# Normalised rows stored by the mixer epilogues, scale and shift moved into columns

### What does this kernel compute?

```python
xp = layer_norm(ALPHA * xp + mp[2] * op, ln_mix_g[l], ln_mix_b[l])      # the mixer epilogue
fp = expert_choice_moe(modulate(xp, mp[3], mp[4]), router_w[l], ...)    # modulate: x * (1 + scale) + shift
xp = layer_norm(ALPHA * xp + mp[5] * fp, ln_ffn_g[l], ln_ffn_b[l])

def expert_choice_moe(x, router_w, w1, w3, w2):
    aff = jax.nn.softmax((x @ router_w).astype(jnp.float32), axis=-1)
    gate, idx = lax.top_k(jnp.swapaxes(aff, 1, 2), cap)                 # 256 tokens for each expert
    xg = jax.vmap(lambda xb, ib: xb[ib])(x, idx)
    hid = jax.nn.silu(xg @ w1) * (xg @ w3)                              # each expert: 1024 -> 2048 -> 1024
    yg = (hid @ w2) * gate
```

### What does the change do?

The stored rows are now the normalised ones alone. The product of norm gain and modulation scale (`mixA`) and the joint shift (`mixB`) are made once as columns, one value per feature. The router's weights are multiplied by `mixA`, and a row of logit biases `lgb` is made from `mixB`; the gathered rows get `mixA` and `mixB` as ScalarE's scale and bias where they are evicted. `xres` is no longer normalised in place in the epilogue: the mean and the reciprocal deviation are kept in `fm`, and `finish_norm` applies them. Five broadcast row loads of a layer are gone. The ring of weight slots begins elsewhere, three pieces fewer are turned to bfloat16 for layer 1, and the first expert weights are issued at other places.

```diff
-NHALF = (18, 31)
+NHALF = (18, 28)
-        moe_pieces(0, (0, 1, 4, 5, 2, 3, 6, 7))
+        moe_pieces(0, (4, 5, 0, 1, 2, 3, 6, 7))
-        moe_pieces(1, (0, 1, 4, 5, 2, 3, 6, 7))
+        moe_pieces(1, (5, 0, 1, 4, 2, 3, 6, 7))
...
+        def pe_modcols(e):
+            e.wait_ge(mr_add, 1)
+            for j in range(4):
+                mm = e.transpose(ps[5][:, 64 + 12 * j:76 + 12 * j], rowb[:, j * 128:(j + 1) * 128], identf[0:12, 0:12])
+            mm.then_inc(mc_tr, 1)
+        def dve_modcols(e, dv):
...
+            for l in range(2):
...
+                e.scalar_tensor_tensor(out=mixA[:, l], in0=s4, scalar=1.0, in1=gc, op0=ALU.add, op1=ALU.mult).then_inc(dv.sem, dv.up())
+                e.scalar_tensor_tensor(out=mixB[:, l], in0=s4, scalar=1.0, in1=bc, op0=ALU.add, op1=ALU.mult).then_inc(dv.sem, dv.up())
+                e.wait_ge(dv.sem, dv.n)
+                e.tensor_tensor(out=mixB[:, l], in0=mixB[:, l], in1=s3, op=ALU.add).then_inc(dv.sem, dv.up())
+                e.tensor_tensor(out=rw[:, l], in0=rwf[:, l], in1=mixA[:, l].unsqueeze(2).to_broadcast([P, 8, NE]), op=ALU.mult).then_inc(mix_ok, 1)
+                e.wait_ge(dv.sem, dv.n)
+                e.tensor_tensor(out=rwB[:, l], in0=rwf[:, l], in1=mixB[:, l].unsqueeze(2).to_broadcast([P, 8, NE]), op=ALU.mult).then_inc(mix_ok, 1)
+        def pe_logit_bias(e):
+            e.wait_ge(mix_ok, 4)
+            e.wait_ge(const_ok, NCONST + 2)
+            for l in range(2):
+                for kc in range(KC):
+                    mm = e.matmul(ps[0][:, 256 + NE * l:272 + NE * l], onesf, rwB[:, l, kc, :], start=kc == 0, stop=kc == KC - 1)
+            mm.then_inc(lgb_mm, 1)
...
         def act_epilogue(e, l):
...
-                    e.activation(out=xres[:, tc, :], in_=xres[:, tc, :], func=AF.Identity, bias=s[:, 5:6], scale=s[:, 4:5]).then_inc(ep_xn, 1)
+                    e.activation(out=xm_tok[:, tc, :], in_=xres[:, tc, :], func=AF.Identity, bias=s[:, 5:6], scale=fm[:, 0, tc:tc + 1]).then_inc(xm_ok, 1)
...
-        def dve_rows(e, dv, rows):
-            e.scalar_tensor_tensor(out=rows['lnb'], in0=rows['s4p'], scalar=1.0, in1=rows['lnb'], op0=ALU.add, op1=ALU.mult).then_inc(dv.sem, dv.up())
...
         def dve_epilogue(e, dv, l):
...
-                    e.reciprocal(out=s[:, 4:5], in_=s[:, 6:7]).then_inc(dv.sem, dv.up())
+                    e.reciprocal(out=rstd, in_=s[:, 6:7]).then_inc(dv.sem, dv.up())
+                    e.tensor_scalar(out=fm[:, 1, t - 1:t], in0=s[:, 2:3], scalar1=32.0, scalar2=None, op0=ALU.mult).then_inc(dv.sem, dv.up())
...
-                if t >= 2:
-                    tc = t - 2
-                    e.wait_ge(ep_xn, NT * l + tc + 1)
-                    e.tensor_tensor(out=xg_t[tc % 2], in0=xres[:, tc, :], in1=rows['s4p'], op=ALU.mult).then_inc(dv.sem, dv.up())
-                    e.wait_ge(dv.sem, dv.n)
-                    e.tensor_tensor(out=xm_tok[:, tc, :], in0=xg_t[tc % 2], in1=rows['s3'], op=ALU.add).then_inc(xm_ok, 1)
...
             def evict_xg(e_):
...
-                    e.activation(out=xgT[e_ % 2][:, 4 * (b - 6):4 * (b - 5), :], in_=psb(b).rearrange("p (a b) -> p a b", b=256),
-                                 func=AF.Copy).then_inc(msem['gev'], 1)
+                    for dc in range(4 * (b - 6), 4 * (b - 5)):
+                        ins = e.activation(out=xgT[e_ % 2][:, dc, :], in_=psb(b)[:, (dc % 4) * 256:(dc % 4 + 1) * 256], func=AF.Identity,
+                                           bias=mixB[:, l, dc:dc + 1], scale=mixA[:, l, dc:dc + 1])
+                    ins.then_inc(msem['gev'], 1)
...
-            for k, n in (('g2', 48), ('s4p', 48), ('ln', 64), ('s3', 32)):
-                e.wait_ge(row_ld[k], n)
-            dve_rows(e, dv, rows1)
-            dve_epilogue(e, dv, 1, rows1)
+            e.wait_ge(row_ld['g2'], 48)
+            dve_epilogue(e, dv, 1)
...
+            step(e.tensor_tensor(out=lgs, in0=lg_ps, in1=lgb[:, l].unsqueeze(1).to_broadcast([P, 16, NE]), op=ALU.add))
...
             def finish_norm(tc):
                 xs = xres[:, tc, :]
-                step(e.scalar_tensor_tensor(out=xs, in0=xs, scalar=ALPHA, in1=xr_g, op0=ALU.mult, op1=ALU.mult))
-                e.scalar_tensor_tensor(out=xs, in0=xr_b, scalar=ALPHA, in1=xs, op0=ALU.mult, op1=ALU.add).then_inc(dv.sem, dv.up())
+                step(e.scalar_tensor_tensor(out=xs, in0=xs, scalar=fm[:, 1, tc:tc + 1], in1=xr_g, op0=ALU.add, op1=ALU.mult))
+                e.scalar_tensor_tensor(out=xs, in0=xs, scalar=fm[:, 0, tc:tc + 1], in1=xr_b, op0=ALU.mult, op1=ALU.add).then_inc(dv.sem, dv.up())
...
-            halve(e, NHALF[0] - nhalf[0], True)
+            issue(e, 'w3_0_0_0')
+            halve(e, NHALF[0] - 2 - nhalf[0], True)
             pool_moe(e, gp, 0)
...
-            halve(e, NHALF[0] + NHALF[1] - 2 - nhalf[0], True)
+            e.wait_ge(ug_ok, NT)
+            issue(e, 'w1_1_0_0')
+            halve(e, NHALF[0] + NHALF[1] - 3 - nhalf[0], True)
             pool_moe(e, gp, 1)
         def pool_moe(e, gp, l):
...
-            issue(e, f'w3_{l}_0_0')
-            e.wait_ge(xm_ok, NT * (l + 1))
+            if l == 1:
+                issue(e, 'w2_1_0_0')
+                e.wait_ge(ep_gm, 4 * NT)
             issue(e, order[order.index(f'w1_{l}_0_0') + 5])
-            if l == 1:
-                halve(e, 2, True)
+            halve(e, (2, 3)[l], True)
...
-            e.wait_ge(*wused(pieces['modc1_0_0']))
-            e.wait_ge(*wused(pieces['modc1_0_1']))
-            for i, key in ((2, 'g2'), (3, 's3'), (4, 's4p')):
-                sp_modrow_back(e, 0, i, key, rows0[key])
-            for nm, to in (('ln_mix_g0', 'lng'), ('ln_mix_b0', 'lnb')):
-                sp_row(e, nm, 'ln', rows0[to])
+            e.wait_ge(mc_tr, 1)
+            sp_modrow_back(e, 0, 2, 'g2', g2_rows[0])
```

More of the change, by code:

```diff
@@ L187, in build_program @@
         rw = A.alloc('rw', [P, 2, 8, 16], BF16)
+        mixA = A.alloc('mixA', [P, 2, 8], F32)
+        mixB = A.alloc('mixB', [P, 2, 8], F32)
+        lgb = A.alloc('lgb', [P, 2, NE], F32)
+        fm = A.alloc('row_fm', [P, 2, NT], F32)
         R1 = A.sub(NT * D * 4)
@@ L329, in build_program @@
         cols_ok = sem('cols_ok')
-        row_ld = {k: sem(f'row_ld_{k}') for k in ('g2', 's3', 's4p', 'ln', 'g5', 'f', 'x')}
+        row_ld = {k: sem(f'row_ld_{k}') for k in ('g2', 'spb', 'g5', 'f', 'x')}
         nrow = {k: 0 for k in row_ld}
@@ L333, in build_program @@
         mr_add, mr_ld, mr_st = sem('mr_add'), sem('mr_ld'), sem('mr_st')
+        mc_tr, mix_ok, lgb_mm = (sem(n) for n in ('mc_tr', 'mix_ok', 'lgb_mm'))
         vst = Region(nc, P4.base, P4.size).alloc('vst', [NV, 128], F32)
@@ L394, in dve_modrows @@
             e.tensor_tensor(out=rowb, in0=rowb, in1=ps[5][0:12, :], op=ALU.add).then_inc(mr_add, 1)
+        def pe_modcols(e):
[5 more added lines that the diff above has]
+            e.wait_ge(mc_tr, 1)
+            e.tensor_copy(out=mcol.rearrange("p n j -> p j n"), in_=ps[5][:, 64:112].rearrange("p (j n) -> p j n", n=12)).then_inc(dv.sem, dv.up())
+            e.wait_ge(sguc_ld, 16)
+            e.wait_ge(rw_ld, 64)
+            e.wait_ge(dv.sem, dv.n)
+            for l in range(2):
+                s3, s4 = (mcol[:, 2 * (3 * l + i):2 * (3 * l + i) + 2, :].rearrange("p h j -> p (h j)") for i in (1, 2))
+                gc, bc = sguc[:, 16 + 16 * l:24 + 16 * l], sguc[:, 24 + 16 * l:32 + 16 * l]
+                e.scalar_tensor_tensor(out=mixA[:, l], in0=s4, scalar=1.0, in1=gc, op0=ALU.add, op1=ALU.mult).then_inc(dv.sem, dv.up())
[3 more added lines that the diff above has]
+                e.tensor_tensor(out=rw[:, l], in0=rwf[:, l], in1=mixA[:, l].unsqueeze(2).to_broadcast([P, 8, NE]), op=ALU.mult).then_inc(mix_ok, 1)
+                e.wait_ge(dv.sem, dv.n)
+                e.tensor_tensor(out=rwB[:, l], in0=rwf[:, l], in1=mixB[:, l].unsqueeze(2).to_broadcast([P, 8, NE]), op=ALU.mult).then_inc(mix_ok, 1)
[6 more added lines that the diff above has]
+            mm.then_inc(lgb_mm, 1)
         def sp_modrows(e):
@@ L437, in build_program @@
         rnnT = Region(nc, rnn_r.base, rnn_r.size).alloc('rnnT', [P, 4, T], BF16)
[L438 to L442, removed]
+        g2_r = P4.sub(4096)
+        g2_rows = [Region(nc, g2_r.base, 4096).alloc('row0_g2', [P, D], F32)]
+        rowb = Region(nc, g2_r.base, 4096).alloc('rowb', [12, 512], F32)
         xst_r = over(R1)
@@ L502, in build_program @@
         stO = rn.alloc('stO', [64, 128], F32)
+        mcol = rn.alloc('mod_cols', [P, 12, 4], F32)
+        rwf, rwB = (rn.alloc(f'rw_{n}', [P, 2, 8, NE], F32) for n in ('f', 'b'))
+        onesf = rn.alloc('onesf', [P, 128], F32)
         bd_ld = sem('bd_ld')
@@ L510, in ep_places @@
         def ep_places(l, r):
-            return ([r.alloc(f'ep_g{l}{i}', [P, 512], F32) for i in range(2)], [r.alloc(f'ep_xg{l}{i}', [P, D], F32) for i in range(2)],
+            return ([r.alloc(f'ep_g{l}{i}', [P, 512], F32) for i in range(2)],
```

(42 more changed lines are left out.)

37 lines of the change are left out of this document (17 added, 20 removed).

### What does the profiler show before the change?

One profiled execution on the slowest core, in us unless ns is written; L12 is line 12 of the kernel. 1 busy time (PEld: TensorE's weight loads), 2 busy tenths in 40 slices (PEclk: granted clock), 3 DMA queues, 4 the chain that ended last, 5 costly groups with the idle time before them and its releaser, 6 DMA issues.

```text
span 3292.2 us, 49595 instructions; the slowest of 8 cores (3240.2 to 3292.2 us)
## 1 busy us (share of the span) xinstructions
PE 2637.9 (80%) x17182; PEld 1626.9 (49%) x17360; DVE 1713.0 (52%) x4393; ACT 806.7 (25%) x1438; POOL 384.9 (12%) x642
## 2 busy tenths in 40 slices
PE   3878664788888888888978755578988899999993
PEld 2443233555555555555534322455665566666550
DVE  1568986444443434344556867554434444343548
ACT  2588550111111111111035924111111111111102
POOL 2401010111111111111000001111111111111000
PEclk9999796999999999999989978799999988888885
DMA  9999999999999999999998999899999999999942
GB/s 200 162 125 141 181 177 178 187 191 189 182 181 182 185 186 182 181 182 182 179 135 113 117 142 166 163 198 190 192 187 194 189 189 193 189 193 192 184 97 102
DMA packets 136284, 566.08 MB, mean 172 GB/s; under 512 B 15638, under 2 KB 53844, under 8 KB 86764
## 3 DMA queue, kind: packets, MB, share of 16 engines
q0 software_dynamic: 117632, 511.35, 91.4%
q1 hardware_dynamic: 18412, 51.54, 5.1%
HBM read 984.97 MB, written 72.41 MB: 321 GB/s over the span
## 4 chain that ended last, share of the span: by engine, by line
PE 43%; DMA 35%; DVE 10%; issue 7%; ACT 4%; POOL 0%; DVEq 0%; ACTq 0%; SPq 0%; POOLq 0%
DMA wslot<-moe_w 31%; PE ps L1015 9%; PE ps L964 8%; PE ps L1031 8%; PE ps L1008 8%; DMA wslot<-w_in 1%; PE ps L1068 1%; PE ps L551 1%; DVE hit L1557 1%; PE ps L975 1%; DVE xres L1607 1%; PE ps L725 1%; PE ps L832 1%; DMA row_lnb<-rowsrc 1%; DVE mxs L1483 1%
## 5 line engine op out<-in xcount | busy, mean ns | idle before, releaser
L1015 PE MATMUL ps<-xgT,wslot 128*128 128x256 bf16 x4096 | 594.9, 294 | 194.4 <-DMA wslot<-moe_w 194.2
L1645 DVE TENSOR_TENSOR hid<-silu,ps 128x256 bf16<-128x256 f32 x512 | 215.3, 421 | 907.3 <-ACT silu L1263 907.1
L1263 ACT ACTIVATE silu<-ps 128x256 f32<-128x256 f32 x512 | 196.2, 383 | 1749.8 <-PE ps L1015 1749.7
L1008 PE MATMUL ps<-xgT,wslot 128*128 128x256 bf16 x4096 | 589.7, 292 | 9.6 <-DVE hid L1645 3.7
L1015 PEld LDWEIGHTS ps<-xgT,wslot 128*128 128x128 bf16 x4096 | 424.4, 105 | 288.5 <-issue 213.8
L1031 PE MATMUL ps<-wslot,hid 128*128 128x512 bf16 x2032 | 502.3, 393 | 22.3 <-DVE hid L1645 22.3
L1605 DVE SCALAR_TENSOR_TENSOR xres<-xres,ps 128x512 f32<-128x512 f32 x512 | 348.9, 687 | 283.4 <-PE ps L964 282.7
L964 PE MATMUL ps<-yg,selT 128*128 128x512 bf16 x1808 | 459.0, 396 | 21.8 <-DVE xres L1605 10.0
L1008 PEld LDWEIGHTS ps<-xgT,wslot 128*128 128x128 bf16 x4096 | 425.4, 105 | 101.5 <-issue 17.7
L1031 PEld LDWEIGHTS ps<-wslot,hid 128*128 128x128 bf16 x2048 | 204.7, 100 | 279.2 <-issue 101.6
L292 POOL DMA_DIRECT2D wslot<-moe_w x335 | 181.2, 541 | 1309.7 <-PE ps L1031 708.7
(11 more groups left out here) (275 smaller groups left out, 2542.1 us busy)
## 6 DMA issues: line engine op xcount, KB each, us to landing
wslot<-moe_w POOLq DMA_DIRECT2D x335, 1024.0 KB, 34.5
moe_half<-moe_w POOLq DMA_DIRECT2D x49, 1024.0 KB, 20.5
wslot<-moe_half POOLq DMA_DIRECT2D x49, 1024.0 KB, 30.1
wslot<-mod_w POOLq DMA_DIRECT2D x24, 1024.0 KB, 21.2
xst<-x_in SPq DMA_DIRECT2D x4, 2048.0 KB, 18.1
xres<-x_in SPq DMA_DIRECT2D x16, 512.0 KB, 13.3
xm_rows<-xm_tok SPq DMA_DIRECT2D x32, 256.0 KB, 15.0
y<-xres SPq DMA_DIRECT2D x16, 512.0 KB, 2.6
```

The source lines that it names most:

```text
L1008: mm = e.matmul(ps[b][:, 0:256], wslot(p1)[:, dc, fc * 128:(fc + 1) * 128], xgT[e_ % 2][:, dc, :], start=dc == 0, stop=dc == KC - 1)
L1015: mm = e.matmul(ps[b][:, 256:512], wslot(p3)[:, dc, fc * 128:(fc + 1) * 128], xgT[e_ % 2][:, dc, :], start=dc == 0, stop=dc == KC - 1)
L1263: e.activation(out=s1[fc % 2], in_=ps[4 + fc % 2][:, 0:256], func=AF.Silu).then_inc(msem['silu'], 1)
L1645: e.tensor_tensor(out=hid[fg % 2][:, fc, :], in0=s1[fc % 2], in1=ps[4 + fc % 2][:, 256:512], op=ALU.mult).then_inc(msem['hid'], 1)
```

### What were the times without the change?

| what | value |
|---|---|
| time, median of 3 executions | 3268.67 us (3266.81 to 3330.43) |
| the profiled execution | span 3292.2 us on the slowest core, 3240.2 us on the fastest |
| busy share: PE, DVE, ACT, POOL | 80%, 52%, 25%, 12% |
| mean granted TensorE clock: cores 0 to 3, cores 4 to 7 | 0.916, 0.887 |
| DMA | 566.08 MB moved, mean 172 GB/s; HBM read 984.97 MB |
| chain that ended last | PE 43%, DMA 35%, DVE 10%; `DMA wslot<-moe_w` alone 31% |
| epilogue of layer 0; of layer 1 | about 385 to 480 us; about 1936 to 2031 us |
| experts of layer 0; of layer 1 | about 547 to 1660 us; about 2096 us to the end |
| TensorE's waits for `wslot<-moe_w` at L1015: 562 to 1660, 2112 to 2660, 2660 to 3292 us | 129.6 us, 61.4 us, none |
| ScalarE eviction of `xgT`, 128x1024 (L1255) | 1.02 us each, 64 of them |
| ScalarE `silu`, 128x256 (L1263) | 383 ns each |

### What happened to the run time?

The kernel now needs 0.8% less time.

The changed kernel takes 3242.82 us (median of 6 executions, 3236.12 to 3259.8) beside 3272.36 us for the kernel before (6 executions). The ratio is 0.992, with a 95% interval of 0.9891 to 0.9949: about 26 us faster, where 47 were forecast. The three chips used differ by some 30 us in the time of the kernel before, so absolute times are compared within one chip only. Of the broadcast row loads of a layer four are gone, not five as the account of the change has it; that of the gating row (`row_g`) stays.

A forecast was written before the change was run, and what follows sets the result against it. VectorE was taken to bound the epilogue, DMA the experts until about 2660 us of layer 1, then TensorE. 3268.7 - 12 (layer 0) - 37 (layer 1) + 3 (evictions) gave 3222 us, with 3196 to 3254 us holding it 8 times in 10.

The forecast's parts named there:

- the wait for the last broadcast row: Before layer 1's epilogue: the wait of 25.3 us for the last broadcast row goes.
- the passes behind it: Layer 1, behind the wait for the last broadcast row: three passes of 1.2 us go with it.
- the epilogue's pace: Each epilogue: two VectorE passes of 1.22 us per tile go; 16 tiles take some 78 us instead of 92, gaining about 14.
- layer 1's experts start 42 us earlier: Layer 1: about 14 us from the epilogue and about 28 us from the wait and its passes let experts start earlier.
- 37 us of it would be kept: Layer 1's experts: the layer ends on TensorE with DMA share at 0.84, so about 37 us of the earlier start remain.
- the slower evictions: Experts: ScalarE's eviction goes from 1.02 us to four of about 0.38, 1 us more per expert; perhaps 3 us in all.
- Layer 0 stays DMA-bound to its end and keeps about 12 us: Layer 0's experts: DMA limits them to their end, and about 12 us of the epilogue's 14 us gain remain.
- the DMA work taken out: Each layer: five rows of 512 KB fewer, 2.5 MB, 14 us at 185 GB/s; three conversions fewer, up to 31 us in layer 1.
- TensorE afterwards: Layer 1's experts after about 2660 us: TensorE, no longer DMA, is the limit, busy for 574.68 of 632 us.
- The way to the other side: Experts: small evictions and late bfloat16 pieces cost 2 us per expert over 32, DMA gives nothing back; about 3290 us, no separate chance.

### Why was the prediction right and where it was not?

Right was the direction, and the size in layer 1. The prediction said that the wait for the last broadcast row (25.3 us) and the passes behind it go, and that the epilogue's pace improves, so layer 1's experts start 42 us earlier. Counted from the end of layer 0's experts they start 39.8 us earlier: 28.9 us up to the second epilogue and 10.9 us in it and the routing. It said that 37 us of it would be kept, less 3 us for the slower evictions, so 34 us; 32.9 us reached the end (39.8 less the 6.9 that the stretch from the first gather to the end took longer).

**The main cause of the gain is that the second epilogue no longer waits for broadcast rows.** In the kernel before, VectorE stood still for 25 us until the row `row_lnb` had landed. With those row loads and the wait for them put back alone, and everything else as changed, the kernel took 1.0004 times the time of the kernel before instead of 0.992, and it needed 259.3 us from the end of layer 0's experts to the second epilogue, where a neighbour on the same chip without the wait needed 235.3 us. The three conversions fewer are not the cause by themselves: the kernel before with only these taken out took 0.9993. They may well be a condition of it: the changed kernel with all 31 conversions was not tried. In the kernel before, the last conversion of layer 1 landed 2 us ahead of the end of routing on cores 0 and 2, and 3 us behind it on cores 1, 3 and 5, where the first gather waited for it. In the changed kernel routing ends 32.3 us earlier (cores 0 to 3), and with three conversions fewer the first gather still comes 0.8 to 4.9 us behind it, where 0.8 us means no wait. Three more, two in flight at 24.4 us each, would hold it up by as much as 37 us, an estimate.

The epilogue's pace was forecast in its kind and oversized: 14 us for each epilogue, with TensorE taking over from VectorE. From the first to the last gating product, 16 tiles took 82.2 us and take 72.7 us, so 9.5 us; TensorE did take over, busy for 74.10 of 93 us. Two idle passes put back in both epilogues made that 83.2 us again. By the traces this cost 7.6 us up to the first gather, and by the fastest executions 11 to 12 us.

Wrong was layer 0. The step that failed is "Layer 0 stays DMA-bound to its end and keeps about 12 us". Layer 0 ended 6.4 us later than before, and 10.1 us later on a second chip, between the kernel before with 28 conversions in layer 1 and the changed kernel with the last conversions of layer 0 issued ahead of the weights. Three things stood behind it.

First, the late router load. The prediction counted what the diff takes out of the DMA work and overlooked what it moves: the router's weights now come as float32 in the middle of the recurrent branch, in rows of 16 numbers, 64 bytes. These two loads of 64 KB took 39.3 and 65.0 us to land, a 1 MB modulation weight issued at 256.9 us landed only after 33.3 us, TensorE stood still for 18.7 us (4.6 to 22.3 us over the cores), and the busy share of the DMA engines fell to 0.66 and 0.37 in two stretches of 20 us. The first epilogue started 8.8 us later. With the router's weights loaded at the start as before, that stall is gone. The first epilogue then starts at 378.5 us instead of 390.4 us, and layer 0's experts end at 1666.6 us instead of 1681.3 us, in a kernel with the late load (and with two idle passes in each epilogue) on the same chip. The kernel took 3248.6 to 3252.6 us where the changed kernel took 3257.7 to 3264.5 us, about 10 us less. The 64 bytes fit the Trainium skill: its page "DMA: Bandwidth & Descriptors" (Specifications) asks for at least 512 bytes in a transfer for line rate. No run here changed the size of the pieces, only where the load stands; at the start of the kernel such loads took 42 and 51 us to land, and TensorE's waits for modulation weights stayed at 2.2 us or less.

Second, the faster epilogue did not reach the experts of layer 0. From its start to the end of routing 11.1 us were gained, but the first gather now waited for the last conversion, and TensorE's first expert product, 10.1 us behind the end of routing before, stood 20.3 us behind it. With the last conversions issued ahead of the weights the first gather came 10.4 us earlier, its rows took longer to land, and TensorE's first expert product came no earlier (556.9 against 555.7 us). So a transfer set the start of these experts in either case. Whether an earlier start would have been lost to DMA, as the prediction has it, this doesn't show: on that chip the experts of layer 0 took 1131.6 to 1133.7 us from their first product, whether it came at 544.7 or at 561.7 us, which speaks against it, though what delays the start may delay the end as well.

Third, the DMA work taken out was counted too high: five rows, 2.5 MB and 14 us in each layer. The diff takes out four, 2 MB, or 11 us by the same rate. Even without the late load, layer 0 would have ended only some 5 to 8 us earlier than before (14.7 less 10.1 or 6.4, an estimate across chips and at most), so the 12 us weren't there in full.

Half wrong was the cost of the evictions. The prediction priced one of 128x256 at 0.38 us, as `silu` is, and so 1 us more per expert; it took 0.574 us, and 1.7 us more per expert. The Trainium skill, "ScalarE: Activation LUTs" (What ACT_TABLE_LOAD costs), gives 186 ns plus 0.833 ns per element, and about 93 ns for each per-partition operand. By that, 256 elements with a scale and a bias take 585 ns and with neither 399 ns, an estimate that the trace's 574 ns (eviction) and 384 ns (`silu`) bear out. The 3 us for all of them came out in size and not in place. With the evictions turned back to two copies (scale and shift left out), the stretch from the first gather of layer 1 to the end was 1196.3 us beside 1198.6 and 1199.1 us with them, but the difference lies ahead of the first expert product, which came 8.9 us behind the gather instead of 11.4 and 11.7; behind it nothing is lost (1187.3 beside 1187.2 and 1187.5 us), where the prediction saw TensorE setting the pace. Of the 6.9 us on the first chip some 4 stay open. The three pieces that are no longer converted are a candidate: between two kernels that both have 28, on the second chip, the same stretch grew by 3.3 us only. No two traces on one chip compare 28 with 31.

A last step was misread without harm to the sum. "TensorE afterwards" was taken from the slowest core's stretch behind 2660 us, where the granted clock was 0.78. A core of the other die in the same execution had 0.92 there and still waited for weights (kernel before, core 2, 2660 to 3265 us; stretch, then longest wait):

```profile
2660.00:3265.00 605.00, 502.94 (x3364) 316.32 (x3361) 311.11 (x856) 84.48 (x185) 57.77 (x97) 0.92 0.88 174
```

```profile
PE ps L1015 <- DMA wslot<-moe_w: 43.3, 17, 3.9
```

At the normal clock TensorE waits for weights there too, and the page of the slowest core showed an execution in which the clock, not the kernel, had moved the limit. The way to the other side that the prediction named, late bfloat16 pieces starving TensorE among the experts, did not happen: at the product where nearly all waits for expert weights fall, they add up to 225.3 us on the changed kernel's page and to 226.8 us on core 2 of the kernel before.

The time of 3242.82 us lies in the range of 3196 to 3254 us, in its upper part, although the term of layer 0 had the wrong sign; the range was wide enough for that. On cores 0 to 3 the sum reads: 6.4 us lost in layer 0, 39.8 gained before layer 1's experts, 6.9 lost in them, 26.5 us in all. On the second chip, between the two kernels named above, it reads 10.1 lost, 27.5 and 5.6 gained, 3.3 lost, 19.6 in all after rounding: the wait for the rows is worth the same there, and the epilogue and the routing less, since the first gather comes 4.6 us behind the end of routing on average, most of it waiting for a conversion.

### What carries over to other kernels?

When a diff takes transfers out, count them in the trace, and list also those that it moves, with the time at which they will run: two loads of 64 KB, moved into a stretch where the next weight was needed, cost about 10 us beside the 26 us that the whole change gained. Ask what releases the first work of the next stage. Where it was a transfer, as the last conversion in layer 0, 11 us gained ahead of it were worth next to nothing; where a compute engine waited for one late transfer, as the second epilogue did, taking that wait away was worth its full 24 us, although the DMA engines were full during it (a share of 1.03). Before a limit is read from a stretch of the slowest core, look at the granted clock there and at a core of the other die.

### What did the runs show of the hardware?

Two loads of 64 KB in 64-byte rows took 39 and 65 us to land behind and beside full weight transfers, and 42 and 51 us at the start of the kernel. A 1 MB piece issued 52 us behind them landed after 33 us, where such pieces took 10 to 20 us in the same place without them. The DMA engines were then 0.37 busy and moved 59 GB/s, with one such piece outstanding until 290.2 us. What held it up the trace doesn't show.

A ScalarE instruction of 128x256 took 574 ns with a scale and a bias per partition (the eviction of `xgT`) and 384 ns without (`silu`); issued back to back, eight of the former took 3.75 us, 0.47 us each, against 1.02 us for one of 128x1024. So the split into columns adds 1.7 us of ScalarE's time per expert (3.75 less twice 1.02), as this stretch of the changed kernel shows (start, length):

```profile
554.23 3.75 ACT L1283 ACTIVATE xgT<-ps,mixB,mixA 128x256 bf16<-128x256 bf16 x8 [70.19 <-PE ps L1014]
```
